# A hybrid attention layer on eight cores: weight loads read from contiguous blocks of HBM

## The edit

The host writes the weights of each load as one block: for partition 0 its 16 KB (8 KB for a load of one chunk, 2 KB for the last four), then those of partition 1, and so on, the blocks in the order of the loads. The array in HBM becomes one-dimensional, with the same number of bytes. The kernel takes the block of a load, views it as 128 rows and writes it to the same columns of the ring as before. A row of a load is followed in HBM by that of the next partition, where it was 950,272 bytes away.

```diff
                 first, width = STARTS[ORDER[i]], n * WIDTHS[ORDER[i][0]]
-                sp.dma_start(ring_cols[:, SLOT * (i % RING):SLOT * (i % RING) + width],
-                             d["w_rows"][:, first:first + width]).then_inc(landed[i % RING], 16)
+                block_of = d["w_rows"][P * first:P * (first + width)].rearrange("(p n) -> p n", p=P)
+                sp.dma_start(ring_cols[:, SLOT * (i % RING):SLOT * (i % RING) + width], block_of)\
+                    .then_inc(landed[i % RING], 16)
...
-    rows = np.empty((P, ROW_END), np.float32)
-    for name, c in ORDER:
-        rows[:, STARTS[name, c]:STARTS[name, c] + WIDTHS[name]] = chunks[name][c]
+    rows = np.concatenate([np.concatenate([chunks[name][c] for name, c in ORDER[i:i + n]], axis=1).ravel() for i, n in LOADS])
```

## The computation

```python
xn = rmsnorm(h, norm_g)
aq, ak, av, agate, iq, ik, iw, cq, ckv, kr, bgate, mg = split_proj(xn @ w_in)   # w_in (2048, 9872)
o_a = dsa_attend(aq, keys_a, values_a, iq, index_keys, iw, qpos, kpos)          # top-k sparse attention
y_a = (o_a * jax.nn.silu(agate)) @ w_o_a                                        # (1024, 2048)
qb  = jnp.einsum('btc,chd->bthd', rmsnorm(cq, q_norm_g), w_uq)                  # (512, 8, 192)
o_b = mla_attend(q_nope, q_rope, ckv, krope, w_uk, w_uv, qpos, kpos)            # latent attention
y_b = (o_b * jax.nn.silu(bgate)) @ w_o_b                                        # (1024, 2048)
g   = jax.nn.sigmoid(mg)
h   = h + (g[..., :2048] * y_a + g[..., 2048:] * y_b) @ w_out                   # (2048, 2048)
y   = rmsnorm(h, final_g)
```

## Baseline

| what | value |
|---|---|
| time, median of 2 runs | 399.37 us (394.99 and 403.76) |
| profiled execution, its own time | 394.17 us |
| its span on the slowest core | 392.4 us (cores: 389.9 to 392.4) |
| TensorE matmul busy | 319.7 us, 81% of the span |
| VectorE / ScalarE busy | 113.1 us / 68.9 us |
| moved by DMA | 126.88 MB, mean 323 GB/s |
| weight loads | 47 of 2 MB, 21 of 1 MB, 4 of 256 KB |
| issue to landing of a 2 MB load, median | 20.4 us |

### Its profile

One profiled execution on the slowest core, in us unless ns is written; L12 is line 12 of the kernel. 1 busy time (PEld: TensorE's weight loads), 2 busy tenths in 40 slices (PEclk: granted clock), 3 DMA queues, 4 the chain that ended last, 5 costly groups with the idle time before them and its releaser, 6 DMA issues.

```text
span 392.4 us, 4167 instructions; the slowest of 8 cores (389.9 to 392.4 us)
## 1 busy us (share of the span) xinstructions
PE 319.7 (81%) x1742; PEld 166.9 (43%) x1742; DVE 113.1 (29%) x315; ACT 68.9 (18%) x148; POOL 4.0 (1%) x15
## 2 busy tenths in 40 slices
PE   0656999998899999989886999999487568687664
PEld 0631876566688373423221553753122112153222
DVE  0985736303332697002200112149200010100002
ACT  2952102202323104211112012001020000000002
POOL 1000000000000000002000000000000000000000
PEclk9998899999999999999997999999878989898999
DMA  7999999999999989999999999999999999999991
GB/s 190 293 347 349 324 334 349 337 340 344 347 339 334 337 277 283 322 337 337 341 336 345 340 337 342 352 321 336 332 336 333 333 341 350 342 334 340 342 323 60
DMA packets 13291, 126.88 MB, mean 323 GB/s; under 512 B 1884, under 2 KB 2974, under 8 KB 4568
## 3 DMA queue, kind: packets, MB, share of 16 engines
q1 hardware_dynamic: 12384, 125.49, 95.4%
q10 hardware_dynamic: 888, 1.12, 1.0%
HBM read 126.14 MB, written 0.46 MB: 323 GB/s over the span
## 4 chain that ended last, share of the span: by engine, by line
DMA 45%; PE 42%; DVE 8%; SPq 2%; ACT 1%; issue 1%; ACTq 0%; DVEq 0%
DMA ring<-in_w_rows 45%; PE ps L354 19%; PE ps L374 4%; PE ps L376 3%; PE ps L375 3%; PE ps L660 2%; PE ps L384 2%; DVE w_lo L934 1%; PE ps L682 1%; DVE work L1107 1%; DVE stat L1106 1%; PE ps L588 1%; PE ps L608 1%; PE ps L625 1%; PE ps L614 1%
## 5 line engine op out<-in xcount | busy, mean ns | idle before, releaser
L354 PE MATMUL ps<-ring,x_own 128*64 128x512 f32 (+1 forms) x576 | 133.2, 602 | 15.4 <-DMA ring<-in_w_rows 15.4
L354 PEld LDWEIGHTS ps<-ring,x_own 128*64 128x64 f32 x576 | 39.7, 142 | 84.8 <-issue 64.6
L374 PE MATMUL ps<-x_hi,w_hi 128*128 128x288 f32 x144 | 45.4, 315 | 18.7 <-DVE x_lo L942 13.3
L376 PE MATMUL ps<-x_hi,w_lo 128*128 128x288 f32 x144 | 44.4, 308 | 0.0
L375 PE MATMUL ps<-x_lo,w_hi 128*128 128x288 f32 x144 | 44.3, 308 | 0.0
L374 PEld LDWEIGHTS ps<-x_hi,w_hi 128*128 128x128 f32 x144 | 29.1, 202 | 23.3 <-issue 18.7
L682 PE MATMUL ps<-ring,m_t 128*64 128x512 f32 (+1 forms) x180 | 30.4, 485 | 10.4 <-DMA ring<-in_w_rows 10.4
L709 ACT CAST w_hi<-ring 128x512 fp32r<-128x512 f32 x36 | 19.6, 618 | 66.8 <-DMA ring<-in_w_rows 60.9
L375 PEld LDWEIGHTS ps<-x_lo,w_hi 128*128 128x128 f32 x144 | 29.1, 202 | 0.0
L934 DVE TENSOR_TENSOR w_lo<-ring,w_hi 128x512 fp32r<-128x512 f32 x36 | 22.5, 686 | 22.4 <-ACT w_hi L709 22.3
L376 PEld LDWEIGHTS ps<-x_hi,w_lo 128*128 128x128 f32 x144 | 28.8, 200 | 0.0
(11 more groups left out here) (278 smaller groups left out, 255.6 us busy)
## 6 DMA issues: line engine op xcount, KB each, us to landing
ring<-in_w_rows SPq DMA_DIRECT2D x47, 2048.0 KB, 20.4
ring<-in_w_rows SPq DMA_DIRECT2D x21, 1024.0 KB, 22.1
x_all<-in_x_all SPq DMA_DIRECT2D x4, 576.0 KB, 11.2
ring<-in_w_rows SPq DMA_DIRECT2D x4, 256.0 KB, 19.0
ckv_tok<-in_cache_mla_ckv ACTq DMA_DIRECT2D x1, 512.0 KB, 27.4
x_raw<-in_x_own SPq DMA_DIRECT2D x1, 288.0 KB, 13.7
ak_t<-in_cache_a_k SPq DMA_DIRECT2D x1, 256.0 KB, 16.7
v_tok<-in_cache_a_v ACTq DMA_DIRECT2D x1, 256.0 KB, 15.3
```

The source lines that it names most:

```text
L354: last = nc.tensor.matmul(ps[64 * half:64 * half + 64, n % 2, 0:cols.stop - cols.start], x_own[:, k, :], w[:, i, cols], start=k == 0, stop ...
L374: nc.tensor.matmul(out, w_hi[:, k, :], x_hi[:, k, :], start=k == 0, stop=False)
L376: last = nc.tensor.matmul(out, lo[:, k, :], x_hi[:, k, :], start=False, stop=k == KD - 1)
```

## On the chip

Run time went up by 1.2%.

The change makes the kernel slower. On the chip of the comparison the kernel before took 393.90 to 394.99 us in its undisturbed runs and the changed one 398.03 to 400.32 us: a ratio of 1.0123, 95% interval 1.0092 to 1.0155. The medians over all runs, 404.43 us before and 400.32 us after, say the opposite only because seven of ten runs of the kernel before and five of eleven of the changed one were executions in which some cores had a lower granted clock; they stay out of the ratio. In a second comparison, on a chip where the kernel before took some 399 us, the ratio came out the same, 1.012 (1.0091 to 1.0149).

A forecast was written before the change was run, and what follows sets the result against it. The prediction took the kernel to be bound by its weight stream: from 394.99 us, a 1% gain over 380 us of streaming (3.8 us) gave about 391 us, with 382 to 397 holding it 8 times in 10.

The forecast's parts named there:

- the weight stream bounds the kernel: Whole kernel: one queue carries 125.49 of 126.88 MB, and its packets hold the 16 DMA engines 95.4% of the span.
- the engines were at nine tenths or more from slice 2 to slice 38 of 40: Profile before the change: DMA engines nine tenths busy or more over these slices, given as support for the stream bound.
- the change leaves the number and size of packets alone: Weights' queue: bytes, issues, destinations and slots stay; packets as many as now, 12384, 10 KB on average.
- only the time of a packet could change, by how the reads spread over the memory: Weight loads from HBM: the time of one packet can change, as the step between pieces falls from 950,272 bytes to 16,384.
- a denser read may win back some 1%, 3.8 us: Over 380 us of streaming: denser reads recover part of the wandering rate, about 1%, 380 x 0.01 = 3.8 us.
- The dips of the rate between 321 and 352 GB/s: Slices at full DMA share: part of the wander is the memory's; some low slices are waits for free slots.
- The rival that was named: Weight stream: all engines read within 2 MB, packets 3% longer, 11 us, about 406 us; slower by over 2% given 0.07.
- A change within 2%: Whole kernel time: within 2% of the time before, chance 0.66; faster by over 2% 0.27, slower by over 2% 0.07.

## Afterwards

### Why the prediction was wrong

The main cause of the measured outcome: the rows of a load now start 16 KB apart in HBM, and at that distance the same packets are read more slowly and less evenly. That the distance does it is shown by runs of the same blocks with unread bytes between the rows. With 4 KB between them the kernel took 1.0041 of the time before, with 16 KB 1.0052, without any 1.012.

How the time is lost was read from two traces taken on two chips, on each of which the kernel before takes 399 us. The rate in those moments in which all 16 DMA engines work is about 0.7% lower: 338.9 GB/s before against 336.5 from 20 to 140 us, 341.3 against 339.0 from 160 to 380 us. The kernel is a stream of 125.49 MB with hardly a gap, so over 380 us that is, as an estimate, 380 x 0.007 = 2.7 us; another 0.5 us is longer idle time of the DMA engines around 150 us. The sum, 3.2 us, is close to the 3.0 us by which the last load was seen to land later (from 160 us on the engines were idle 0.3 us less, which the sum leaves out). The measured ratio of 1.012 is more, 4 to 5 us, and the rest was not taken apart.

The direction of the rate holds in every pair from one chip, its size varies. On one chip long rows ran at 341.3 GB/s from 160 to 380 us and blocks, read for the last 81 of the 119 chunks, at 337.7 (1.1% less); on the other long rows, read after 38 chunks in blocks, ran at 340.0 and blocks throughout at 339.0 (0.3% less). The first two traces of the two kernels, 343.5 against 341.6, say the same (0.6% less). Nor is this rate all of it: with rows 32 KB apart it was as low as at 16 KB (336.0 and 338.7), yet the kernel lost less than half as much. The engines were idle for 1.07 us from 160 to 380 us there, against 1.95 at 16 KB and 2.25 in the kernel before. That more even packets save this idle time is likely and not shown.

- That the weight stream bounds the kernel was right. A change that touched nothing but addresses lengthened the kernel about as much as the stream: with rows exactly 1 MB apart the rate on one core fell from 334 to 237 GB/s (20 to 140 us) and from 337 to 248 (160 to 380 us), and the time rose to 549.95 us, with no instruction added or removed.
- The reading that the engines were at nine tenths or more from slice 2 to slice 38 of 40 missed slice 15, which stands at eight tenths and 277 GB/s. The stream stops in part there, around 150 us; nothing in the forecast rests on it.
- That the change leaves the number and size of packets alone was right: 12384 packets and 125.49 MB on the queue, before and after.
- That only the time of a packet could change, by how the reads spread over the memory, was right too. The step that failed is the next one, that a denser read may win back some 1%, 3.8 us. Its sign is wrong: the stream lost some 0.7% of its rate and the kernel 1.2% of its time. The dips of the rate between 321 and 352 GB/s were read as a loss that density would cure; nothing in the trace said so, and no row gave the size of 1%. It was the kernel with the long rows that had the even packets: 95 of 100 packets of 16 KB took less than 1152 ns and 39% took the fastest time (up to 620 ns), against 1248 ns and 48% in blocks. The rival that was named, engines that meet in the same parts of the memory when they read within 2 MB, had the right direction, though no trace shows where reads meet; it was priced at packets 3% longer and 406 us, and measured 0.7% of the rate, 1.2% of the time.
- The predicted 391 us with a range up to 397 missed the 398.03 to 400.32 us of the undisturbed runs. A change within 2% was called the likeliest and came true, but a change of 1.2% whose interval starts at 0.9% is a loss and not noise.

Where it is lost: with blocks for the first 38 chunks alone the kernel lost 0.21% (0.01 to 0.40), with blocks for the other 81 alone 0.95% (0.45 to 1.44), together 1.16% against the 1.2% of blocks throughout. Each part costs something by itself, so it is not a matter of one delicate stage. How the loss is shared is not settled. By the times the first 38 chunks carry hardly a fifth of it, yet in the trace of the changed kernel their last load was already 1.5 us late at 142 us, half of the 3.0 us at the end.

What of the layout does it is half known. Of five distances between the rows of a 2 MB load (in the blocks, the rows of a 1 MB load lie less far apart: 8, 12 and 16 KB), 16 KB costs 1.2% (1.0091 to 1.0149), 20 KB 0.41% (0.19 to 0.63), 32 KB 0.52% (0.25 to 0.80), 928 KB (950,272 bytes, the kernel before) nothing by definition, 1,024 KB 38% (one execution). A simple rule of powers of two doesn't fit (32 KB can't be told from 20), nor does one of length alone (1,024 KB is the worst). The Trainium skill, page "DMA: Bandwidth & Descriptors", section "Latency and other measured facts", tells that a row pitch at a large power of two slows copies of 16 KB rows between tensors in HBM, and that a few KB of padding restore the rate. The run with rows 1 MB apart agrees, for loads from HBM into SBUF: 549.95 us against 399. The same entry names contiguous tiles as the other cure. Here they are far better than 1 MB rows, yet 1.2% worse than long rows at a distance that is no power of two. Whether and where reads collide in the memory no trace shows, and whether the other cores, which run the same loads at about the same time, have a part in it was not tried.

### What to carry to other kernels

When a kernel is a stream at full DMA share, the addresses in HBM are a knob of their own, and contiguous is not by itself the best place on it: packets of 16 KB gained nothing here from being neighbours, and the distance between the rows of a load cost 1% (16 KB) or 38% (1 MB). Try two or three distances, time them on all cores, and try long rows off exact powers of two. A loss of 1% in such a kernel isn't visible on one core: read means over all undisturbed cores, packet times by percentile, and landing times of the same load in both traces.

### What the runs showed of the hardware that was not expected

- The size of a packet does not alone set its time. 16 KB took 611 ns most often, and 16 engines at that pace would move, as an estimate, 16 x 16,384 / 611 = 429 GB/s; the mean packet took 768 ns and the stream ran at about 340 GB/s, and with rows 1 MB apart the same packets took 1041 ns. The Trainium skill, page "HBM Reference", section "Specifications (TRN2)", gives about 358 GB/s for each of two cores that share a stack; the 40 us stretches here stay below it, at 330 to 342 in the rows of the kernel before.
- Unevenness and mean are different things. Blocks left the mean packet almost alone (768 to 769 ns, and 772 to 776 in the two traces from chips on which the kernel before takes 399 us) and moved both ends of its distribution, and the time from the first of a load's 16 completions to the last grew from 2.6 to 3.4 us in the latter two. Nor does the mean packet tell the time of the kernel: with rows 32 KB apart it was 780 ns, more than in blocks, in a kernel that was faster.
- One change of a row's length by a tenth, to exactly 1 MB, made the kernel take 38% longer.
- A single profiled execution is a poor witness for how far apart cores end. On the first chip six cores of the changed kernel ended within 5.5 us and the eight of the kernel before within 2.5; on another chip it was 5.9 to 6.8 us in four executions with blocks and 3.7 to 7.1 us in sixteen of the kernel before. So it isn't shown that blocks drive the cores apart.
